# Retention: the product of decayed scores and values in three short-format products, the norm weights on ScalarE

### What is the reference?

```python
scores = jnp.einsum('bhncd,bhnmd->bhncm', qc, kc) * decay_intra[None, :, None]
o_intra = jnp.einsum('bhncm,bhnmv->bhncv', scores, vc)
...
o = from_chunks(o_intra + jnp.moveaxis(o_inter, 0, 2))
o = head_norm(o, gn_gain, center=True) * jax.nn.silu(g.astype(F32))   # gain after the norm
return o.astype(h.dtype) @ w_out
```

### Which lines change?

The centred values and the decayed scores are each written as a high part (F32R) and a low part, in the space of `lat`, and each product of `pv` becomes three: high by high, high by low, low by high. The centring's two operations write the high part; after a drain two more write the low part. VectorE adds two operations for the scores' parts. ScalarE applies the norm's gain (halved once at the start) in four copies out of PSUM instead of one plain copy, so VectorE multiplies by the root in one operation instead of four; the gate's product is cut into two pieces, one ahead of the variance.

```diff
@@ -371,6 +371,9 @@
         sq_r = gen[:, 0:1024].rearrange("p (a t) -> p a t", a=4)
 
         ones_r, sq_sum = lat[:, 9, 0, 0:128], lat[:, 8]
+        lat_flat = lat[:, 0:6].rearrange("p a b t -> p (a b t)")
+        v_parts = lat_flat[:, 0:2048].rearrange("p (h k c) -> p h k c", h=2, k=2)
+        sd_parts = lat_flat[:, 2048:2816].rearrange("p (h c) -> p h c", h=2)
         v_sum, v_mean = small[:, 208:210], small[:, 216:218]
 
 
@@ -929,7 +932,11 @@
                             act.wait_ge(S["ret_pv"], i * 1 + (first + 1))
                             o_psum = mx[:, 3:5].rearrange("p b c -> p (b c)")
                             A(gen[:, 0:1024], o_psum, ACT.Square).then_inc(S["ret_squares"], 1)
-                            A(kv[:, 0:1024], o_psum, ACT.Copy).then_inc(S["ret_o"], 1)
+                            g0 = VEC["gn_gain"][0] + 4 * first
+                            for n in range(4):
+                                ins = A(o_r[:, n], o_psum[:, T * n:T * n + T], ACT.Copy,
+                                        scale=vec[:, bass.ds(i * 4 + (g0 + n), 1)])
+                            ins.then_inc(S["ret_o"], 1)
                         if j >= 9:
                             n = j - 9
                             act.wait_ge(evacuated, O(j - 3, 1 + NB))
@@ -1163,6 +1170,8 @@
             TT(wd[:, :, 32:64], wdt[:], wd[:, :, 0:32].bitcast(F32), ALU.subtract).then_inc(S["dt_split"], 1)
             a, b, c = (vec[:, VEC[n][0]:VEC[n][1]] for n in ("final", "norm1_2", "final_norm1_2"))
             TT(c, a, b, ALU.mult)
+            gn0, gn1 = VEC["gn_gain"]
+            TS(vec[:, gn0:gn1], vec[:, gn0:gn1], 0.5, None, ALU.mult)
             a_v = VEC["ssd_conv"][0]
             TS(vec[:, a_v:a_v + 30 * GROUPS], vec[:, a_v:a_v + 30 * GROUPS], 0.5, None, ALU.mult)
 
@@ -1746,8 +1755,7 @@
 
                     def gated(a, b):
                         dve.drain()
-                        return STT(out=o_r[:, a:b], in0=o_r[:, a:b], scalar=0.5, in1=sg_r[:, a:b], op0=ALU.mult,
-                                   op1=ALU.mult)
+                        return TT(o_r[:, a:b], o_r[:, a:b], sg_r[:, a:b], ALU.mult)
 
                     def gate(n):
                         dve.wait_ge(S["ret_tanh"], i * 4 + (4 * first + n + 1))
@@ -1764,12 +1772,17 @@
                             dve.wait_ge(S["ret_scores"], i * 1 + (first + 1))
                             dve.wait_ge(S["decay_loaded"], i * 16 + 16 * (first + 1))
                             TT(sd, mx[:, 0, 0:384], dec, ALU.mult).then_inc(S["decay_used"], 1)
+                            hi_lo((sd_parts[:, 0], sd_parts[:, 1]), sd)
                         if j == 8:
                             dve.wait_ge(half_copied, outputs(name, i)(5, 1))
                             TS(v_mean, v_sum, -1.0 / 512, None, ALU.mult)
                             dve.drain()
                             for k in range(2):
-                                ins = TS(vrow_r[:, k], vrow_r[:, k], v_mean[:, k:k + 1], None, ALU.add)
+                                TS(v_parts[:, 0, k], vrow_r[:, k], v_mean[:, k:k + 1], None, ALU.add)
+                            dve.drain()
+                            for k in range(2):
+                                ins = STT(out=v_parts[:, 1, k], in0=vrow_r[:, k], scalar=v_mean[:, k:k + 1],
+                                          in1=v_parts[:, 0, k].bitcast(F32), op0=ALU.add, op1=ALU.subtract)
                             ins.then_inc(S["ret_vcent"], 1)
                         if j >= 9:
                             gate(j - 9)
@@ -1782,9 +1795,12 @@
                         if first == 0 and j % 3 == 0 and not (opening and j == 0):
                             final_norm(j // 3)
                         if j == 10:
+                            dve.drain()
+                            dve.wait_ge(S["ret_o"], i * 1 + (first + 1))
+                            TT(o_r[:, 0:2], o_r[:, 0:2], sg_r[:, 0:2], ALU.mult)
                             variance(i * 1 + (NORM[name] + 1), 5, 512, vt_r[:, 0:256])
                         if j == 11:
-                            gated(0, 3).then_inc(S["ret_gated"], 1)
+                            gated(2, 3).then_inc(S["ret_gated"], 1)
                         split(name, i, j, 0)
                         if opening and j == 0:
                             ret_variance()
@@ -1796,11 +1812,7 @@
                         if j >= 8:
                             evac(name, i, j - 2, sg_r[:, j - 8], scale=rstd[:, 0:T])
                         if j == 10:
-                            dve.wait_ge(S["ret_o"], i * 1 + (first + 1))
-                            g0 = VEC["gn_gain"][0] + 4 * first
-                            for n in range(4):
-                                STT(out=o_r[:, n], in0=o_r[:, n], scalar=vec[:, bass.ds(i * 4 + (g0 + n), 1)],
-                                    in1=rq[:, 256:512], op0=ALU.mult, op1=ALU.mult)
+                            TT(o_r, o_r, rq[:, 256:512].unsqueeze(1).to_broadcast([P, 4, T]), ALU.mult)
                         if j == 11:
                             dve.wait_ge(S["ret_hi"], i * 1 + (first + 1))
                             yy = ys[:, bass.ds(i * 4, 3)]
@@ -2373,11 +2385,15 @@
                     def pv():
                         pe.wait_ge(S["ret_vcent"], i * 1 + (first + 1))
                         pe.wait_ge(S["decay_used"], i * 1 + (first + 1))
+                        terms = (0, 0), (0, 1), (1, 0)
                         for n in range(4):
                             dst = mx[:, 3 + n // 2, T * (n % 2):T * (n % 2) + T]
-                            mm(dst, vrow_r[:, 0, 128 * n:128 * n + 128], sd[:, 0:256], start=True, stop=False)
-                            ins = mm(dst[:, 128:256], vrow_r[:, 1, 128 * n:128 * n + 128], sd[:, 256:384],
-                                     start=False, stop=True)
+                            for k, (a, b) in enumerate(terms):
+                                mm(dst, v_parts[:, a, 0, 128 * n:128 * n + 128], sd_parts[:, b, 0:256], start=k == 0,
+                                   stop=False)
+                            for k, (a, b) in enumerate(terms):
+                                ins = mm(dst[:, 128:256], v_parts[:, a, 1, 128 * n:128 * n + 128],
+                                         sd_parts[:, b, 256:384], start=False, stop=k == 2)
                         ins.then_inc(S["ret_pv"], 1)
 
                     for j in range(12):
```

### What does the profiler show before the change?

The page is one execution under the profiler, slowest core; times in us unless marked ns, Lnnn a source line. Parts: engine busy times, 40 slices in busy tenths (PEclk is TensorE's granted clock), DMA queues, the critical chain, the costliest instruction groups (busy, mean ns, idle before and its releaser), DMA issues.

```text
span 2658.7 us, 42561 instructions
## 1 busy us (share of the span) xinstructions
PE 2646.4 (100%) x14592; PEld 2285.8 (86%) x14592; DVE 1901.7 (72%) x2966; ACT 1387.8 (52%) x2082; POOL 158.5 (6%) x274
## 2 busy tenths in 40 slices
PE   9999999999999999999999999999999999999998
PEld 7888888888888888888888888888888888888887
DVE  6766778888778777776777657666787575675675
ACT  5555467775556555565545545555554343443443
POOL 4000000000000111000000000000046000000000
PEclk9999999999999999999999999999999999999999
DMA  7655565555673545665555555555556656556553
GB/s 293 197 188 189 191 220 182 180 191 185 189 252 127 177 143 162 203 207 188 179 191 177 184 188 184 171 180 177 195 185 206 197 185 192 196 184 200 190 184 132
DMA packets 120301, 501.20 MB, mean 189 GB/s; under 512 B 9328, under 2 KB 9712, under 8 KB 82704
## 3 DMA queue, kind: packets, MB, share of 16 engines
q1 hardware_dynamic: 115312, 479.76, 54.0%
q0 software_dynamic: 3744, 17.94, 2.1%
q10 hardware_dynamic: 1152, 2.31, 0.2%
HBM read 492.58 MB, written 7.38 MB: 188 GB/s over the span
## 4 chain that ended last, share of the span: by engine, by line
PE 96%; DVE 1%; ACT 1%; DMA 1%; issue 0%; DVEq 0%; SPq 0%; ACTq 0%
PE pj L1948 43%; PE pj L1954 22%; PE pj L1978 7%; PE pj L1982 7%; PE pj L1981 7%; PE mx L1948 1%; PE pj L2420 1%; DMA raw<-in_w_mem 1%; PE mx L1954 1%; PE mx L2378 1%; PE mx L1996 1%; PE pj L2137 0%; ACT w_hi L556 0%; DVE w_lo L1022 0%; PE pj L2423 0%; PE mx L2307 0%
## 5 line engine op out<-in xcount | busy, mean ns | idle before, releaser
L1022 DVE TENSOR_TENSOR w_lo<-raw,w_hi 128x1024 fp32r<-128x1024 f32 (+1 forms) x1010 | 1134.1, 1129 | 479.7 <-ACT w_hi L556 466.8
L556 ACT ACTIVATE w_hi<-raw 128x1024 fp32r<-128x1024 f32 (+1 forms) x1010 | 981.1, 977 | 713.3 <-PE pj L1948 325.9
L1948 PE MATMUL pj<-hs,w_hi 128*128 128x512 f32 x3664 | 1161.8, 398 | 0.4 <-DVE gen L1035 0.2
L1954 PEld LDWEIGHTS pj<-hs,w_lo 128*128 128x128 f32 x3664 | 688.3, 188 | 161.9
L1954 PE MATMUL pj<-hs,w_lo 128*128 128x256 f32 x3664 | 720.3, 278 | 0.0
L1948 PEld LDWEIGHTS pj<-hs,w_hi 128*128 128x128 f32 x3664 | 561.3, 189 | 4.9 <-issue 1.9
L1948 PE MATMUL pj<-ys,w_hi 128*128 128x512 f32 x1200 | 377.2, 396 | 0.3 <-DVE w_lo L1095 0.3
L563 ACT ACTIVATE half<-pj 128x256 f32<-128x256 f32 x355 | 134.6, 379 | 339.1 <-PE pj L1954 319.6
L1954 PEld LDWEIGHTS pj<-ys,w_lo 128*128 128x128 f32 x1200 | 225.4, 188 | 53.2
L1954 PE MATMUL pj<-ys,w_lo 128*128 128x256 f32 x1200 | 236.0, 278 | 0.0
L1978 PE MATMUL pj<-w_hi,ys 128*128 128x512 f32 x560 | 218.4, 390 | 0.0
(11 more groups left out here) (376 smaller groups left out, 2327.2 us busy)
## 6 DMA issues: line engine op xcount, KB each, us to landing
raw<-in_w_up SPq DMA_DIRECT2D x64, 1024.0 KB, 4.8
raw<-in_w_down SPq DMA_DIRECT2D x64, 1024.0 KB, 5.7
raw<-in_w_ssd SPq DMA_DIRECT2D x48, 1024.0 KB, 4.9
raw<-in_w_ret_a SPq DMA_DIRECT2D x48, 1024.0 KB, 4.8
raw<-in_w_ret_b SPq DMA_DIRECT2D x48, 1024.0 KB, 4.8
raw<-in_w_out SPq DMA_DIRECT2D x64, 640.0 KB, 3.9
raw<-in_w_gate SPq DMA_DIRECT2D x32, 1024.0 KB, 4.8
raw<-in_w_mla SPq DMA_DIRECT2D x32, 512.0 KB, 3.6
```

Source lines behind the costliest of these rows:

```text
L556: A(hi, w, ACT.Copy).then_inc(hi_ready, 1)
L1022: TT(lo, w, hi.bitcast(F32), ALU.subtract).then_inc(split_ready, 1)
L1948: ins = mm(bank, w_hi[:, s + g, u], moving[t], start=opens and t == 0, stop=False)
L1954: ins = mm(bank[:, 0:T], w_lo[:, s + g, u], moving[t][:, 0], start=False, stop=closes and t == order[-1])
```

### What were the times without the change?

| | before |
|---|---|
| median of 3 runs (lowest to highest) | 2660.44 us (2660.18 to 2660.67) |
| profiled execution: time / span | 2660.41 us / 2658.7 us |
| TensorE products (PE) busy | 2646.4 us (100%), 14592 instructions |
| VectorE (DVE) busy | 1901.7 us (72%), 2966 instructions |
| ScalarE (ACT) busy | 1387.8 us (52%), 2082 instructions |
| chain that ended last | PE 96%, DVE 1%, ACT 1%, DMA 1% |
| granted TensorE clock, mean | 0.999 |

### What did the forecast say?

The prediction took TensorE, busy 100% of the span, to bound the kernel. On top of the kernel before, +9 us of wait and +1 us of products gave 2671 us, range 2663 to 2683.

### Faster or slower?

New time over old: 1.0038, so close to no change.

The changed kernel takes 2670.08 us (median of 6 runs, 2669.92 to 2671.51) against 2660.38 us for the kernel before: 9.7 us more, a ratio of 1.0038 with a 95% interval of 1.0027 to 1.0048.

The account below looks back on a forecast made before the run.

Parts of the forecast that it names:

- The wait: Ahead of each retention head's value products: low parts come late, TensorE stands about 1.1 us, +9 us over eight heads.
- No place gives it back: Across the kernel: TensorE, busy 100% of the span, has no other idle time to lose, so the +9 us stays.
- The products: Three short-format products of each width per value block: most likely 0.69 us against 0.66 us, +1 us in the whole kernel.
- the likeliest of three cases: 128 wide short-format product: about a 256 wide one's 0.115 us (+1 us); others half that (-4) or 0.22 us (+11).
- The small parts: Gain on ScalarE and regrouped norm operations: fall where VectorE waits or cancel within about half a microsecond per head.
- The split of the scores: Score splitting on VectorE: falls into stretches where VectorE waits or cancels within about half a microsecond per head.

### Why was the prediction right?

The cause of the 9.7 us is a wait of TensorE, which costs 1.2 us in each of the eight retention heads, for two operations of 750 ns that VectorE now runs between the centring of the values and the signal to TensorE. Two runs show it from both sides. Those two operations alone, put into the kernel before ahead of the same signal, took it from 2660.3 to 2670.2 us. The whole change with the products met four weight tiles (1.4 us) later in TensorE's order, so that the wait falls away, took 2659.5 us.

The terms can be read from one stage of the second head. TensorE takes the weights in tiles, and the products with the low parts of two tiles stand in one row of the timeline. From those of the last two tiles ahead of the product of values and scores to those of the first two behind it, the kernel before has these rows:

```profile
1321.25 0.40 PE L1954 MATMUL pj<-hs,w_lo 128*128 128x256 f32 x2
...
1324.56 0.40 PE L1954 MATMUL pj<-hs,w_lo 128*128 128x256 f32 x2
```

That is 3.31 us. The same stretch, or that around the products where they were moved, is:

| kernel | stretch, us | over before | times 8 |
|---|---|---|---|
| before (1321.25 to 1324.56) | 3.31 | | |
| change with the products met later (1321.73 to 1325.19) | 3.46 | 0.15 | 1.2 |
| before with the delay alone (1322.02 to 1326.57) | 4.55 | 1.24 | 9.9 |
| changed kernel (1322.24 to 1326.92) | 4.68 | 1.37 | 11.0 |

So the wait costs 9.9 us, the products 1.2 us, and together they cost 11.0 us, as much as the changed kernel took over the kernel before with its norm part undone (2671.3 against 2660.3 us). The norm part then gives back about 1.2 us (2671.3 against 2670.1 us), which leaves 9.7 us. This last term is the weakest: it is a difference of medians whose intervals overlap.

Point by point:

- *The wait.* The prediction set 1.4 us of new work on VectorE, drain included, against the 0.41 us by which TensorE came after the centring in the kernel before, and put the wait at 1.1 us a head and 9 us in all; its own figures give 1.0 us. The mechanism was right, and the size close: 1.24 us and 9.9 us. The two operations took 750 ns each and 1.42 us together, where 0.7 and 1.4 us had been estimated. Not in that sum are 0.09 us between the centring and the first of them, 0.05 us from the second one's end to TensorE's start (1322.05 to 1322.14 and 1323.56 to 1323.61 in the changed kernel), and a slower start after the stop; with the delay alone TensorE's first product took 0.54 us to the next (1323.38 to 1323.92) against 0.44 us before.
- *No place gives it back.* TensorE was busy 100% of the span, and the loss of 1.24 us came again in every head and makes up the 9.9 us. The new waits were as long in the last head as in the first. From the products of the second head to those of the third the delay alone took 71.83 us (1323.38 to 1395.21) against 70.57 us before (1321.48 to 1392.05), so that nothing is won back inside a head. That TensorE has no other idle time to lose was not quite so: the kernel before has short waits early in the second head and behind the fourth (0.2 and 0.4 us), but the delay left them there (0.2 and 0.3 us).
- *The products.* The three wide and three narrow short-format products of one of a head's four blocks were to cost 0.69 us by the likeliest of three cases, with a narrow one as dear as a wide one because its weights must be loaded. The trace of the changed kernel shows 0.69 us (three narrow and three wide loads, 1323.95 to 1324.64) against 0.66 us before. With the narrow products cut to 64 columns their loads kept the spacing of 0.115 us and the kernel its time (2670.5 us), so the columns do not set the pace of the narrow ones. That the weights do is supported, not fully shown: plain float32 products elsewhere in the changed kernel, with weights of 64 columns, load 0.05 us apart, but no run changed the weights of these. The Trainium skill, page "TensorE: Matmul & The Clock Gate", section "LDWEIGHTS (loading the stationary operand)", says that a load's time goes with the weights' columns, by its formula an estimated 107 ns for 128; the spacing of 0.115 us, the same for 64, 128 and 256 moving columns, fits that.
- *The small parts.* The norm part was said to cancel within about half a microsecond a head. From the fifth head on it does, to 0.01 us: from the products of the fifth head to those of the sixth it is 71.93 us with it and 71.94 us without. In the first head its four scaled copies on ScalarE (1.57 us against 1.02 us for one plain copy) even cost TensorE a wait of 0.3 us. In sum it is a gain of about 1.2 us by the medians; the records show it only where the first and the fourth head pass into what follows. It hid that the wait was larger than forecast (9.9 instead of 9). That the forecast of 2671 us (its terms give 2670.4) lies within 1 us of the time is in part this cancelling, and so luck.
- *The split of the scores.* It was said to fall into a stretch in which VectorE waits. It did: in the second head of the changed kernel VectorE stands idle for 1.18 us soon after it (up to 1313.68), and no wait of TensorE is for it.

What stays open: the run with the products met later came out 0.9 us below the kernel before, and with products 1.2 us dearer and a norm part 1.2 us cheaper it should have been equal. TensorE's waits early in the second head and behind the fourth are gone in it as well (0.2 and 0.4 us before), but the records do not account for the whole difference, and its interval (0.9987 to 1.0006) includes no difference.

### What carries over to other kernels?

Before one adds operations between a producer and its signal, read from the trace how long the waiting engine would have come after the old signal: here 0.41 us of room against 1.42 us of new work. The difference, 1.0 us, times eight heads gives most of the 9.9 us; the rest is the 0.14 us of gaps around the new work and the 0.10 us of slower products after each stop. Such a loss need not be paid by undoing the change: where the consumer's program order can be shifted, meeting the data 1.4 us later cost nothing here. Count short-format products with fresh weights by their number as long as their moving columns are few; here the pace was the same up to 256 columns.

### What did the runs show of the hardware?

A short-format product with 128 columns of weights of its own took 0.115 us, from load to load, at 64, at 128 and at 256 moving columns alike. At 512 the columns count: in the kernel before two such products take 0.47 us (1318.69 to 1319.16), 0.235 us each.

```profile
1318.69 0.63 PE L1948 MATMUL pj<-hs,w_hi 128*128 128x512 f32 x2
1319.16 0.39 PE L1954 MATMUL pj<-hs,w_lo 128*128 128x256 f32 x2
```

Half of that is 0.118 us, so that at 256 columns, by this estimate, the columns alone would ask for about the same pace.

Before the runs the same pace at 128 and 256 columns had been only the likeliest of three cases; that even 64 columns save nothing means that computing only the causal half of such a product, at these widths, saved nothing on TensorE. In plain float32 the 128 wide part had taken half of the 256 wide one (0.22 against 0.44 us in the timeline before), so that at 128 columns three short-format products (0.34 us) are dearer than one in plain float32, and at 256 columns cheaper.

After a stop of about 1.1 us TensorE's first product was slower: 0.54 us to the next one instead of 0.44 us in plain float32, with the mean granted clock at 0.999 in both runs. The cause was not looked for.
